# One-hot gate planes built token by token, and gathered rows of h kept in DRAM

## The chip, the cores and the metric

The kernel runs on one core of a Trainium2 chip. The metric is the device time of one launch in microseconds (us). Before the change it is 4618.02 us, the median of 3 runs (4616.85 to 4623.83). All numbers of the trace come from one profiled execution of the same kernel, whose span is 4614.7 us.

## The reference

One encoder layer over 1280 tokens of width 1024 (a prompt of 1024 tokens and a sample of 256): a gated linear attention with a Fourier branch, a layer norm that gives h, and then a channel mixer. Only the channel mixer matters here:

```python
qh = (xb @ w_pq).reshape(t, 8, 2, 128)                       # 8 heads, 2 half queries
s = einsum('thpc,hpkc->thpk', qh, peer_keys)                  # 128 keys for each half
s_top, i_top = top_k(s, 16)
cand = s_top[:, :, 0, :, None] + s_top[:, :, 1, None, :]      # 16 x 16 pairs
cand_idx = i_top[:, :, 0, :, None] * 128 + i_top[:, :, 1, None, :]
best, pos = top_k(cand.reshape(t, 8, 256), 16)
idx = take_along_axis(cand_idx, pos)                          # 8 * 16 = 128 experts a token, of 16384
g = softmax(best).reshape(t, 128)
a = gelu(einsum('td,ted->te', xb, peer_u[idx]))
out = einsum('te,ted->td', g * a, peer_v[idx])
```

## The kernel before

The tokens are 10 tiles of 128. The channel mixer treats them in two ways. The first 6 tiles (DT, 768 tokens, ND) are computed densely: for each token a gate matrix of 128 x 128 experts is built, zero but for the 128 chosen ones, and all 16384 experts are evaluated by matmul and weighted by it. The last 4 tiles (GT) are gathered: rows of experts are fetched by indirect DMA and multiplied with rows of h on VectorE.

The program is a row of stages, one function and one block each. All engines meet at the end of a block. Inside a block every engine runs its own list in order, and the lists are tied by semaphores.

- `mix_norm` (from 1.1 to 1.25 ms of the span) computes h. ScalarE there copies y, which is h in natural layout, into the buffer `h_nat` for the 4 gathered tiles (L862).
- `best_keys` and `best_pairs` (to 1972 us) find the 128 experts and weights of a token. At the end of each tile of `best_pairs`, TensorE transposes three 128 x 128 tiles, the weight g and the two indices i and j (L1332), so that tokens lie along the free dimension. ScalarE copies g to f16 (`g_hi`, L1199) and i, j to `ij` (L1200). VectorE computes the rest `g_lo` (L1303) at the head of the next tile. This is done for all 10 tiles.
- `dense_gates` (1972 to 2348 us) builds the gate matrices. With i, j and g of a token down the 128 partitions (one partition for each chosen expert), the gate matrix is the product of two one-hot planes: `hot_j`[e, n] = (j[e] == n), and `hot_g`[e, n] = g[e] * (i[e] == n), with g in two f16 parts. VectorE builds the planes for 8 tokens at once (OCT), in the layout [128, key, token], so that one instruction handles 128 x 1024 elements: L1404 compares for i, L1407 for j, L1409 and L1410 multiply by g_hi and g_lo. There are 96 such groups. TensorE then does 16 matmuls of 128 x 128 for a group (L1425, L1426), reading each token's plane with a step of 8 elements, both as weights and as the moving operand. ScalarE copies 4 tokens at a time out of PSUM (L1439), and SP stores 32 tokens at a time (2 MB) into `gate_scratch` in DRAM (L1388). The planes have a ring of 3 groups: L1407 waits until TensorE is done with the group 3 earlier. The loop body on each engine is 3 times 64 tokens, with the first and the last 2 bodies outside the loop.
- Before its first evacuation ScalarE copies the gathered rows of h from `h_nat` into the columns of `h_hi` and `h_lo` that belong to the gathered tiles and are no longer needed (L1443, function `h_rows`).
- `experts` (2348 to some 4565 us) and `final_norm` follow.

Of the kernel before, what the change touches and what calls it, by code (L numbers as in the profile page):

```python
# [32 lines left out]
P = 128  # L33
# [5 lines left out]
D = 1024  # L39
# [190 lines left out]
def gated_attention(nc, A, R):  # L230
# [3 lines left out]
    with ExitStack() as c:  # L234
# [26 lines left out]
        consts, z_mm, z_ok, soft_ok, cum_ok, e_ok, gated = [sem("a_" + n) for n in  # L261
            "consts z_mm z_ok soft_ok cum_ok e_ok gated".split()]
        kt_mm, kt_ev, s_mm, s_ev, d_mm, st_ok, o_mm, o_ev = [sem("a_" + n) for n in
            "kt_mm kt_ev s_mm s_ev d_mm st_ok o_mm o_ev".split()]
        ms_mm, rms_ok, rec_ok, o_res, o_hi_ok, o_lo_ok, silu_ok, made, act_in, dve_in = [sem("a_" + n) for n in
            "ms_mm rms_ok rec_ok o_res o_hi_ok o_lo_ok silu_ok made act_in dve_in".split()]
# [42 lines left out]
        def _(act):  # L309
            r_all = R.proj[:, M_R:M_R + 4].rearrange("p a b -> p (a b)")  # L310
            act.activation(r_all, r_all, ACT.Silu).then_inc(silu_ok, 1)
            act.wait_ge(consts, 16 * 5)
# [51 lines left out]
        def _(dve):  # L364
# [9 lines left out]
            chain = [0]  # L374

            def link(ins):

                chain[0] += 1
                ins.then_inc(dve_in, 1)
                dve.wait_ge(dve_in, chain[0])  # L380
# [68 lines left out]
            dve.wait_ge(consts, 16 * 5)  # L449
# [7 lines left out]
        def _(pe):  # L457
            pe.wait_ge(consts, 16 * 5)
# [338 lines left out]
def linker(dve, sem):  # L797

    chain = [0]

    def link(ins):
        chain[0] += 1
        ins.then_inc(sem, 1)
        dve.wait_ge(sem, chain[0])
    return link


def mix_norm(nc, A, R):


    with ExitStack() as c:
# [13 lines left out]
        consts, w_hi_ok, w_lo_ok, mm, ax_ok, y_ok, v_ok, sq_ok, h_ok, t_mm, acc_ok, hi_ok, lo_ok, dve_in = [  # L825
            sem("o_" + n) for n in "consts w_hi_ok w_lo_ok mm ax_ok y_ok v_ok sq_ok h_ok t_mm acc_ok hi_ok lo_ok dve_in".split()]
# [3 lines left out]
        def _(sp):  # L830
# [10 lines left out]
            for t in range(2, TT):  # L841
                sp.wait_ge(y_ok, t - 1)
                sp.dma_start(x[:, t % 2], A["x"][t]).then_inc(x_in[t % 2], 16)

        @block.scalar
        def _(act):
# [8 lines left out]
            for t in range(TT):  # L855
# [5 lines left out]
                if t >= DT:  # L861
                    act.activation(R.h_nat[:, t - DT], y[:, t % 2], ACT.Copy)  # L862
# [5 lines left out]
        def _(dve):  # L868
# [4 lines left out]
            link = linker(dve, dve_in)  # L873
            dve.wait_ge(consts, 48)
# [20 lines left out]
        def _(pe):  # L895
            pe.wait_ge(consts, 48)
# [215 lines left out]
def best_pairs(nc, A, R):  # L1112
# [6 lines left out]
    with ExitStack() as c:  # L1119
# [21 lines left out]
        s_g = sb("b_s_g", [P, D], f32)  # L1141

# [5 lines left out]
        consts, dve_in, dif_ok, exp_ok, gij_ok, t_mm, t_ev, g_lo_ok = [sem("b_" + n) for n in  # L1148
            "consts dve_in dif_ok exp_ok gij_ok t_mm t_ev g_lo_ok".split()]
# [5 lines left out]
        LOOPED = DT // 2  # L1155
        block = c.enter_context(nc.Block())
# [24 lines left out]
        def _(act):  # L1181
# [7 lines left out]
            def tile(t, s, peeled, _):  # L1189
# [3 lines left out]
                else:  # L1193
# [6 lines left out]
                act.activation(R.ij[:, :, bass.ds(t * P, P)], ps[:, s, P:3 * P].rearrange("p (a b) -> p a b", a=2),  # L1200
                               ACT.Copy).then_inc(t_ev, 1)
# [16 lines left out]
        def _(dve):  # L1218
# [9 lines left out]
            dve.wait_ge(consts, 32)  # L1228
# [4 lines left out]
            def tile(t, s, peeled, fetched):  # L1233
                count = [0]

                def link(ins):
                    count[0] += 1
                    ins.then_inc(dve_in, 1)
                    wait_apart(dve, dve_in, LINKS * t + count[0])
# [36 lines left out]
                if not (isinstance(t, int) and t == 0):  # L1276
                    wait_apart(dve, t_mm, t)
# [28 lines left out]
            g_low(TT - 1, (TT - 1) % 2)  # L1306

        @block.tensor
        def _(pe):
            pe.wait_ge(w_lo_ok, KW)  # L1310
            pe.wait_ge(p_lo_ok, 1)
            pe.wait_ge(consts, 32)

            def tile(t, s, peeled, _):
# [12 lines left out]
                last.then_inc(e_mm, 1)  # L1327
                pe.wait_ge(gij_ok, t + 1)
# [20 lines left out]
def dense_gates(nc, A, R):  # L1349
# [3 lines left out]
    with ExitStack() as c:  # L1353
        sb = lambda n, s, d: c.enter_context(nc.sbuf_tensor(n, s, d))
        sem = lambda n: R.stack.enter_context(nc.semaphore(n))
        OCT, RING, HALF_T, QUAD = 8, 3, 32, 4
        BODY = 2 * HALF_T
        row = sb("g_row", [P, NKEYS], f32)
        iota = sb("g_iota", [P, NKEYS, OCT], f16)
        hot_i, hot_j = sb("g_hot_i", [P, NKEYS, OCT], f16), sb("g_hot_j", [P, RING, NKEYS, OCT], f16)  # L1360
        hot_g = sb("g_hot_g", [P, RING, 2, NKEYS, OCT], f16)
        out = sb("g_out", [P, 2, N_GROUPS, HALF_T, I_GROUP], f32)
        ps = c.enter_context(nc.psum_tensor("g_ps", [P, 4, QUAD, NKEYS], f32))
        consts, hot_ok, i_ok, mm, ev = [sem("g_" + n) for n in "consts hot_ok i_ok mm ev".split()]
# [16 lines left out]
        def _(sp):  # L1381
            sp.dma_start(row[:], A["iota"].rearrange("(a n) -> a n", a=1).to_broadcast([P, NKEYS])).then_inc(consts, 16)

# [5 lines left out]
            for h in range(2):  # L1389
                sp.wait_ge(stored[h], 16 * (ND // BODY))  # L1390

        @block.vector
        def _(dve):
            dve.wait_ge(consts, 16)
            dve.tensor_copy(iota[:], row[:].rearrange("p (n a) -> p n a", a=1).to_broadcast([P, NKEYS, OCT])
                            ).then_inc(i_ok, 1)
            dve.wait_ge(i_ok, 1)
# [531 lines left out]
```

## Time and profile before

| what | value |
|---|---|
| median of 3 runs | 4618.02 us |
| span of the profiled execution | 4614.7 us |
| stage `dense_gates`, 1972 to 2348 us of the span | 376 us |
| of it: TensorE busy / VectorE busy / ScalarE busy | 360 / 249 / 119 us |
| instructions of VectorE in it | 386 |
| matmuls in it | 1536 |

A row of the profile names an engine (PE is TensorE, PEld its weight load, DVE is VectorE, ACT is ScalarE, POOL is GpSimd, SP is SyncE; a q behind it means the engine's sequencer), a line of the kernel, the operation, the tile written and the tiles read. Matmuls overlap one another, so a busy time of TensorE is read beside the distance between starts. PEclk is the granted TensorE clock as a share of full speed.

### The profile page before, as it was taken

What the parts mean: (1) busy time and instruction counts of PE and PEld (TensorE: products, weight loads), DVE (VectorE), ACT (ScalarE), POOL (GpSimd) and SP (SyncE); (2) the same over time, 40 slices, a digit from 0 to 9 for tenths busy, and PEclk for the clock granted to TensorE, in tenths of its full rate; (3) what the DMA queues carried; (4) which work ended last, traced back from release to release, by engine and by line L of the source; (5) the groups of instructions that cost most, each with busy time, mean ns of one, the idle gap of its engine ahead of it and who ended that gap; (6) DMA issues with size and microseconds to landing.
All of it is one profiled execution on the core that took longest, in us unless ns stands there. A gap on an engine that the chain in (4) does not pass through costs nothing. (4 is left out here: it accounts for less than half of the span.)

```text
span 4614.7 us, 58881 instructions
## 1 busy us (share of the span) xinstructions
PE 3770.5 (82%) x19550; PEld 2045.0 (44%) x19550; DVE 3353.4 (73%) x5560; ACT 1271.7 (28%) x2566; POOL 989.7 (21%) x1048
## 2 busy tenths in 40 slices
PE   7946667997899233389989999999999999999994
PEld 3525543553455111156644444444444445444442
DVE  1043341222589799976659999999999999999998
ACT  2132132222233111133333333333333323333321
POOL 0000000000000000000024434443444444444444
PEclk9966588998999567655579999999999999999997
DMA  2200012101110100034478898898888888888885
GB/s 87 82 3 0 0 79 101 42 14 64 43 41 26 58 0 0 0 108 134 142 252 327 327 335 316 330 341 320 322 338 330 325 334 331 332 335 330 326 321 191
DMA packets 234207, 852.35 MB, mean 185 GB/s; under 512 B 15952, under 2 KB 115088, under 8 KB 162704
## 3 DMA queue, kind: packets, MB, share of 16 engines
q0 software_dynamic: 73728, 536.90, 30.9%
q1 hardware_dynamic: 160400, 314.42, 19.6%
q8 instruction: 46, 0.75, 0.1%
q14 instruction: 33, 0.27, 0.0%
HBM read 790.45 MB, written 60.82 MB: 184 GB/s over the span
## 5 line engine op out<-in xcount | busy, mean ns | idle before, releaser
L69 PE MATMUL x_ps_v<-x_v_hi,x_w_hi 128*128 128x512 f16 x1536 | 605.8, 394 | 134.5 <-DVE x_w_lo L1648 73.9
L1547 POOL DMA_INDIRECT x_rows<-in_peer_uv,x_index x512 | 589.9, 1152 | 408.1 <-POOL x_index L1544 393.1
L1618 DVE SCALAR_TENSOR_TENSOR acc<-x_rows,x_share,acc 128x1024 f32<-128x1024 f32 x512 | 655.3, 1280 | 0.0
L1702 PE MATMUL x_ps_a<-h_hi,x_u_hi 128*128 128x256 f16 (+1 forms) x2048 | 620.2, 327 | 16.7 <-ACT x_u_hi L1560 16.7
L1703 PE MATMUL x_ps_a<-h_lo,x_u_hi 128*128 128x256 f16 (+1 forms) x2048 | 620.1, 327 | 0.0
L1544 POOL COPY x_index<-expert 128x1 uint32 (+1 forms) x512 | 337.8, 660 | 1260.9 <-DVE acc L1618 868.3
L70 PE MATMUL x_ps_v<-x_v_lo,x_w_hi 128*128 128x512 f16 x1536 | 603.6, 393 | 0.0
L71 PE MATMUL x_ps_v<-x_v_hi,x_w_lo 128*128 128x512 f16 x1536 | 602.2, 392 | 0.0
L1571 ACT ACTIVATE x_dots<-x_dots 128x1 f32<-128x1 f32 x512 | 103.9, 203 | 1333.7 <-DVE x_dots L1636 1333.7
L1208 POOL TENSOR_TENSOR b_hits_iota<-b_hits_iota,top_i 128x2048 f16<-128x2048 f16 x10 | 38.4, 3842 | 1917.8 <-DVE b_hits_iota L1274 1917.8
L1636 DVE CUSTOM_DVE_ANT_0 x_rows<-h_lo,x_rows 128x1024 f32<-128x1024 f32 x256 | 312.5, 1221 | 121.1 <-DMA x_rows<-in_peer_uv,x_index 120.4
L1707 PE MATMUL x_ps_a<-h_hi,x_u_lo 128*128 128x256 f16 (+1 forms) x2048 | 374.6, 326 | 0.0
L1425 PE MATMUL g_ps<-g_hot_g,g_hot_j 128*128 128x128 f16 x768 | 318.4, 415 | 7.6 <-DVE g_hot_g L1410 7.6
L1426 PE MATMUL g_ps<-g_hot_g,g_hot_j 128*128 128x128 f16 x768 | 318.6, 415 | 0.0
L1636 DVE CUSTOM_DVE_ANT_0 x_rows<-h_hi,x_rows 128x1024 f32<-128x1024 f32 x256 | 311.4, 1217 | 4.4 <-DMA x_rows<-in_peer_uv,x_index 4.2
L69 PEld LDWEIGHTS x_ps_v<-x_v_hi,x_w_hi 128*128 128x128 f16 x1536 | 154.4, 101 | 346.8 <-issue 100.9
L1702 PEld LDWEIGHTS x_ps_a<-h_hi,x_u_hi 128*128 128x128 f16 x2048 | 200.7, 98 | 154.4 <-ACT x_u_hi L1560 17.7
L1703 PEld LDWEIGHTS x_ps_a<-h_lo,x_u_hi 128*128 128x128 f16 x2048 | 200.7, 98 | 136.5 <-issue 1.7
L1707 PEld LDWEIGHTS x_ps_a<-h_hi,x_u_lo 128*128 128x128 f16 x2048 | 200.4, 98 | 132.4
L71 PEld LDWEIGHTS x_ps_v<-x_v_hi,x_w_lo 128*128 128x128 f16 x1536 | 155.0, 101 | 196.0 <-issue 26.0
L70 PEld LDWEIGHTS x_ps_v<-x_v_lo,x_w_hi 128*128 128x128 f16 x1536 | 154.7, 101 | 185.4 <-issue 21.9
L1672 DVE SCALAR_TENSOR_TENSOR acc<-x_ps_v,acc 128x1024 f32<-128x1024 f32 x192 | 233.7, 1217 | 2.2 <-PE x_ps_v L71 2.2
(279 smaller groups left out, 6747.9 us busy)
## 6 DMA issues: line engine op xcount, KB each, us to landing
x_u_st<-in_peer_u_t SPq DMA_DIRECT2D x128, 512.0 KB
x_v_st<-in_peer_v SPq DMA_DIRECT2D x128, 512.0 KB
gate_scratch<-g_out SPq DMA_DIRECT2D x24, 2048.0 KB, 8.7
x_gate<-gate_scratch SPq DMA_DIRECT2D x32, 1024.0 KB
x_gate<-gate_scratch SPq DMA_DIRECT2D x32, 512.0 KB, 4.2
m_w_st<-in_w_merge SPq DMA_DIRECT2D x8, 1536.0 KB, 6.4
k_w_st<-in_w_route SPq DMA_DIRECT2D x16, 576.0 KB, 3.7
x_rows<-in_peer_uv,x_index POOLq DMA_INDIRECT x512
```

What stands on the lines that cost most here:

```text
L69: pe.matmul(out, lhs_hi, rhs_hi, start=first, stop=False)
L70: pe.matmul(out, lhs_hi, rhs_lo, start=False, stop=False)
L71: return pe.matmul(out, lhs_lo, rhs_hi, start=False, stop=last)
L1425: pe.matmul(ps[:, q % 4, u], hot_j[:, s, :, t], hot_g[:, s, 0, :, t], start=True, stop=False)
L1426: last = pe.matmul(ps[:, q % 4, u], hot_j[:, s, :, t], hot_g[:, s, 1, :, t], start=False, stop=True)
L1544: pool.tensor_copy(index[:, m % RING:m % RING + 1], R.expert[:, tile, bass.ds(hk, 1)]).then_inc(index_ok, 1)
L1547: pool.indirect_dma_start(rows[:, m % RING], None, uv_all, bass.IndirectOffsetOnAxis(ap=index[:, m % RING:m % RING + 1], axis=0)).then_inc ...
L1618: dve.scalar_tensor_tensor(R.acc[:, DT + tile], rows[:, r, D:2 * D], share[:, s:s + 1], R.acc[:, DT + tile], ALU.mult, ALU.add).then_inc(v ...
L1636: dve.tensor_tensor_reduce(out=rows[:, k % RING, 0:D].rearrange("p (k c) -> p k c", k=KO), in0=h_rows(R, tile), in1=rows[:, k % RING, 0:D] ...
L1702: pe.matmul(out, u_hi[:, e, ko], R.h_hi[:, ko, t], start=ko == 0, stop=False)
L1703: pe.matmul(out, u_hi[:, e, ko], R.h_lo[:, ko, t], start=False, stop=False)
L1707: last = pe.matmul(out, u_lo[:, e, ko], R.h_hi[:, ko, t], start=False, stop=ko == KO - 1)
```

## The change

In `dense_gates` VectorE builds the planes token by token, in the layout [128, token, key] with contiguous keys. Each token takes three `tensor_scalar` instructions of 128 x 128 f16 elements, whose compared index and factor are operands of one value per partition, taken from `ij`, `g_hi` and `g_lo`, which become f32. The plane `hot_i` goes away. The ring is 4 groups, and the loop body is 64 tokens, 11 times. TensorE reads contiguous planes.

```diff
-        OCT, RING, HALF_T, QUAD = 8, 3, 32, 4
+        OCT, RING, HALF_T, QUAD = 8, 4, 32, 4
-        iota = sb("g_iota", [P, NKEYS, OCT], f16)
-        hot_i, hot_j = sb("g_hot_i", [P, NKEYS, OCT], f16), sb("g_hot_j", [P, RING, NKEYS, OCT], f16)
-        hot_g = sb("g_hot_g", [P, RING, 2, NKEYS, OCT], f16)
+        iota = sb("g_iota", [P, NKEYS], f16)
+        hot_j = sb("g_hot_j", [P, RING, OCT, NKEYS], f16)
+        hot_g = sb("g_hot_g", [P, RING, OCT, 2, NKEYS], f16)
-        TURNS = 3
+        TURNS = 1
@@ SP of dense_gates, behind the load of g_row and ahead of the stores
+            for tile in range(GT):
+                sp.dma_start(h_rows(R, tile), R.h_dram[tile].rearrange("p (k c) -> p k c", k=KO)).then_inc(h_in, 16)
@@ VectorE of dense_gates
-                    toks = bass.ds(BODY * n + OCT * o, OCT)
-                    each = lambda ap: ap.rearrange("p (a t) -> p a t", a=1).to_broadcast([P, NKEYS, OCT])
-                    dve.tensor_tensor(hot_i[:], iota[:], each(R.ij[:, 0, toks]), ALU.is_equal).then_inc(i_ok, 1)
                     if not first or o >= RING:
                         dve.wait_ge(mm, 2 * (NO * n + o - RING + 1))
-                    dve.tensor_tensor(hot_j[:, s], iota[:], each(R.ij[:, 1, toks]), ALU.is_equal)
-                    dve.wait_ge(i_ok, NO * n + o + 2)
-                    dve.tensor_tensor(hot_g[:, s, 0], hot_i[:], each(R.g_hi[:, toks]), ALU.mult)
-                    dve.tensor_tensor(hot_g[:, s, 1], hot_i[:], each(R.g_lo[:, toks]), ALU.mult).then_inc(hot_ok, 1)
-                    dve.wait_ge(hot_ok, NO * n + o + 1)
+                    for u in range(OCT):
+                        tok = bass.ds(BODY * n + OCT * o + u, 1)
+                        dve.tensor_scalar(hot_j[:, s, u], iota[:], R.ij[:, 1, tok], None, ALU.is_equal)
+                        dve.tensor_scalar(hot_g[:, s, u, 0], iota[:], R.ij[:, 0, tok], R.g_hi[:, tok], ALU.is_equal, ALU.mult)
+                        last = dve.tensor_scalar(hot_g[:, s, u, 1], iota[:], R.ij[:, 0, tok], R.g_lo[:, tok],
+                                                 ALU.is_equal, ALU.mult)
+                    last.then_inc(hot_ok, 1)
@@ TensorE of dense_gates
-                        pe.matmul(ps[:, q % 4, u], hot_j[:, s, :, t], hot_g[:, s, 0, :, t], start=True, stop=False)
-                        last = pe.matmul(ps[:, q % 4, u], hot_j[:, s, :, t], hot_g[:, s, 1, :, t], start=False, stop=True)
+                        pe.matmul(ps[:, q % 4, u], hot_j[:, s, t], hot_g[:, s, t, 0], start=True, stop=False)
+                        last = pe.matmul(ps[:, q % 4, u], hot_j[:, s, t], hot_g[:, s, t, 1], start=False, stop=True)
@@ ScalarE of dense_gates
-            for tile in range(GT):
-                act.activation(h_rows(R, tile), R.h_nat[:, tile].rearrange("p (k c) -> p k c", k=KO), ACT.Copy)
```

`h_nat` goes away. In `mix_norm` SP stores y of the 4 gathered tiles to DRAM, behind its loads of x, and waits for these stores at the end; VectorE waits for the store of a tile before it writes the same half of y two tiles later. In `dense_gates` SP loads the rows back.

```diff
@@ mix_norm
+            for t in range(DT, TT):
+                sp.wait_ge(h_ok, t + 1)
+                sp.dma_start(R.h_dram[t - DT], y[:, t % 2]).then_inc(h_out[t % 2], 16)
+            for s in range(2):
+                sp.wait_ge(h_out[s], 16 * GT // 2)
-                if t >= DT:
-                    act.activation(R.h_nat[:, t - DT], y[:, t % 2], ACT.Copy)
+                if t >= DT + 2:
+                    dve.wait_ge(h_out[t % 2], 16 * ((t - DT) // 2))
@@ ScalarE of best_pairs
+                if fetched:
+                    return
                 wait_apart(act, t_mm, t + 1)
-                act.activation(R.g_hi[:, bass.ds(t * P, P)], ps[:, s, 0:P], ACT.Copy, scale=GSCALE)
-                act.activation(R.ij[:, :, bass.ds(t * P, P)], ps[:, s, P:3 * P]..., ACT.Copy).then_inc(t_ev, 1)
+                act.activation(g_16[:], ps[:, s, 0:P], ACT.Copy, scale=GSCALE).then_inc(g_16_ok, 1)
+                act.activation(R.ij[:, :, bass.ds(t * P, P)], ps[:, s, P:3 * P]..., ACT.Copy)
+                wait_apart(act, g_16_ok, t + 1)
+                act.activation(R.g_hi[:, bass.ds(t * P, P)], g_16[:], ACT.Copy).then_inc(t_ev, 1)
@@ VectorE of best_pairs
-                if isinstance(t, int) and t == 0:
+                if isinstance(t, int) and (t == 0 or t > DT):
                     pass
                 else:
                     g_low(t - 1, 1 - s)
...
-            g_low(TT - 1, (TT - 1) % 2)
@@ TensorE of best_pairs
+                if fetched:
+                    return
```

So `best_pairs` leaves out the transposes, ScalarE's copies and `g_low` for the 4 gathered tiles (`fetched`), and turns g back into f32 for the others. The rest of the diff lets several stages share one semaphore for their constants and one for VectorE's chain of dependent instructions, with the counts carried on; the waits stand where they stood.

## Rows read from the trace of the kernel before

**Rows 1.** Busy time in stretches: length, busy us of each engine (instructions), PEclk, DMA share, GB/s.
```profile
1972.00:2348.00 376.00, 360.17 (x1536) 223.59 (x1536) 248.79 (x386) 118.70 (x196) 0.00 (x0) 0.50 0.47 134
```

**Rows 2.** Waits in dense_gates: who for whom, total us, times, longest us.
```profile
ACT g_out L1439 <- PE g_ps L1426: 248.3, 192, 4.4
DVE g_hot_j L1407 <- PE g_ps L1426: 93.0, 91, 1.1
```

**Rows 3.** Timeline of dense_gates: start us, us, instruction; first group, a loop's return, last evacuation.
```profile
1975.30 0.70 DVE L1395 CAST g_iota<-g_row 128x1024 f16<-128x1024 f32 x1 [3.23 <-DMA g_row<-in_iota]
1976.03 0.69 DVE L1404 TENSOR_TENSOR g_hot_i<-g_iota,ij 128x1024 f16<-128x1024 f16 x1
...
2090.17 0.69 DVE L1404 TENSOR_TENSOR g_hot_i<-g_iota,ij 128x1024 f16<-128x1024 f16 x1 [0.62 <-DVE g_hot_g L1410]
...
2338.12 0.42 PE L1425 MATMUL g_ps<-g_hot_g,g_hot_j 128*128 128x128 f16 x1
2338.35 0.41 PE L1426 MATMUL g_ps<-g_hot_g,g_hot_j 128*128 128x128 f16 x1
...
2338.80 0.60 ACT L1439 ACTIVATE g_out<-g_ps 128x512 f32<-128x512 f32 x1 [1.27 <-PE g_ps L1426]
```

**Rows 4.** VectorE instructions of 128 elements without a per-partition operand, timeline and one line.
```profile
1664.64 0.22 DVE L1269 TENSOR_SCALAR b_part<-b_pos 128x128 uint32<-128x128 uint32 x1
1664.78 0.22 DVE L1270 TENSOR_SCALAR b_part<-b_pos 128x128 uint32<-128x128 uint32 x1
...
L1303 DVE SCALAR_TENSOR_TENSOR g_lo<-b_ps,g_hi x10: 291/292/292, 1605.6 to 1971.8; 128x128 f16<-128x128 f32 x6, 128x128 f32 x4
```

**Rows 5.** Lines with per-partition operands (L430, L1618 one, L792 two), L1672 none: ns min/median/max.
```profile
L430 DVE SCALAR_TENSOR_TENSOR a_state<-a_state,a_cum,a_ps_d x44: 346/348/349, 318.9 to 540.6; 128x128 f32<-128x128 f32 x44
L1618 DVE SCALAR_TENSOR_TENSOR acc<-x_rows,x_share,acc x512: 1269/1280/1345, 2380.5 to 4560.5; 128x1024 f32<-128x1024 f32 x171
L1672 DVE SCALAR_TENSOR_TENSOR acc<-x_ps_v,acc x192: 1208/1218/1226, 2402.2 to 4553.7; 128x1024 f32<-128x1024 f32 x192
L792 DVE TENSOR_SCALAR o_y<-o_y,o_mv x10: 811/814/814, 1139.7 to 1239.9; 128x1024 f32<-128x1024 f32 x10
```

**Rows 6.** Timeline of VectorE in experts, around a per-partition operand.
```profile
2380.51 1.28 DVE L1618 SCALAR_TENSOR_TENSOR acc<-x_rows,x_share,acc 128x1024 f32<-128x1024 f32 x1
2381.71 1.22 DVE L1667 SCALAR_TENSOR_TENSOR x_v_lo<-x_v_st,x_v_hi 128x1024 f16<-128x1024 f32 x1
2382.84 1.08 DVE L1659 TENSOR_TENSOR x_w<-x_g_act,x_gate 128x512 f32<-128x512 f32 x1
```

**Rows 7.** Sequencer of VectorE: a register operation of L1404, and two short instructions of L1253.
```profile
L1404 DVEq FUSED_REGOPS  x69: 57/57/82, 2003.3 to 2265.8; - x69
...
1651.96 0.07 DVE L1253 MATCH_VALUE_LOAD b_pos<-b_best,b_cand 128x8 f32 x1
1652.02 0.42 DVE L1253 FIND_INDEX8 b_pos<-b_best,b_cand 128x8 uint32<-128x256 f32 x1
```

**Rows 8.** Busy time in a stretch of contiguous 128-column matmuls of best_keys, columns as in Rows 1.
```profile
1399.12:1400.80 1.68, 1.68 (x33) 1.68 (x30) 1.45 (x13) 1.44 (x2) 0.00 (x0) 1.00 0.65 261
```

**Rows 9.** DMA issues: KB each, median us to landing.
```profile
gate_scratch<-g_out SPq DMA_DIRECT2D x24, 2048.0 KB, 8.7
o_x<-in_x SPq DMA_DIRECT2D x10, 512.0 KB, 3.5
```

**Rows 10.** Timeline of VectorE between two gathered tiles of best_pairs.
```profile
1848.25 0.28 DVE L1294 SCALAR_TENSOR_TENSOR expert<-b_gij 128x128 uint32<-128x128 f32 x1
...
1849.89 0.29 DVE L1303 SCALAR_TENSOR_TENSOR g_lo<-b_ps,g_hi 128x128 f16<-128x128 f32 x1 [1.36 <-ACT ij L1200]
1850.10 2.28 DVE L1247 TENSOR_TENSOR b_cand<-top_v 128x2048 f32<-128x2048 f32 x1
```

**Rows 11.** Timeline of the last tile of mix_norm and the next stage's first load.
```profile
1243.25 1.06 ACT L862 ACTIVATE h_nat<-o_y 128x1024 f32<-128x1024 f32 x1 [3.60 <-DVE o_y L794]
1246.33 1.22 DVE L878 TENSOR_TENSOR h_lo<-o_ps_t,h_hi 128x1024 f16<-128x1024 f32 x1 [1.98 <-ACT h_hi L865]
```

More of the change, by code:

```diff
@@ L373, in _ @@
             dve.wait_ge(made, 2)
[L374 to L380, printed above, removed]
+            link = linker(dve, R)
             def sums(u, dr):
@@ L794, in layer_norm_steps, with linker @@
     return dve.tensor_tensor(y, y, shift, ALU.add)
-def linker(dve, sem):
-    chain = [0]
+def linker(dve, R):
     def link(ins):
-        chain[0] += 1
-        ins.then_inc(sem, 1)
-        dve.wait_ge(sem, chain[0])
+        R.dve_links += 1
+        ins.then_inc(R.dve_in, 1)
+        dve.wait_ge(R.dve_in, R.dve_links)
     return link
@@ L1147, in best_pairs @@
         ps_p = c.enter_context(nc.psum_tensor("b_ps_p", [P, D], f32))
[L1148 to L1149 removed]
+        dif_ok, exp_ok, gij_ok, t_mm, t_ev, g_lo_ok = [sem("b_" + n) for n in
+            "dif_ok exp_ok gij_ok t_mm t_ev g_lo_ok".split()]
+        g_16_ok = sem("b_g_16_ok")
         iota_ok, hits_ok, picked_ok = sem("b_iota_ok"), sem("b_hits_ok"), sem("b_picked_ok")
@@ L1155, in best_pairs @@
         LOOPED = DT // 2
+        consts, consts_all = R.consts, R.consts_in + 16 * 2
+        R.consts_in = consts_all
+        linked, dve_in = R.dve_links, R.dve_in
+        R.dve_links += LINKS * TT
         block = c.enter_context(nc.Block())
@@ L1187, in _, with tile @@
                     act.activation(p_hi[:], p_st, ACT.Copy).then_inc(p_hi_ok, 1)
-            def tile(t, s, peeled, _):
+            def tile(t, s, peeled, fetched):
                 wait_apart(act, e_mm, t + 1)
@@ L1238, in link @@
                     ins.then_inc(dve_in, 1)
-                    wait_apart(dve, dve_in, LINKS * t + count[0])
-                if isinstance(t, int) and t == 0:
+                    wait_apart(dve, dve_in, LINKS * t + (linked + count[0]))
+                if isinstance(t, int) and (t == 0 or t > DT):
                     pass
@@ L1311, in _, with tile @@
             pe.wait_ge(p_lo_ok, 1)
-            pe.wait_ge(consts, 32)
-            def tile(t, s, peeled, _):
+            pe.wait_ge(consts, consts_all)
+            def tile(t, s, peeled, fetched):
                 if not peeled:
@@ L1390, in _ @@
                 sp.wait_ge(stored[h], 16 * (ND // BODY))
+            sp.wait_ge(h_in, 16 * GT)
         @block.vector
         def _(dve):
[L1394 to L1397, printed above, removed]
+            dve.wait_ge(consts, consts_all)
+            dve.tensor_copy(iota[:], row[:]).then_inc(iota_ok, 1)
+            dve.wait_ge(iota_ok, 1)
             def body(n, turn, first):
@@ L1742, in final_norm @@
         stats, mv = sb("n_stats", [P, 2, 2, 6], f32), sb("n_mv", [P, 2, 4], f32)
-        consts, v_ok, sq_ok, scaled, y_ok, dve_in, stored = [sem("n_" + n) for n in
-            "consts v_ok sq_ok scaled y_ok dve_in stored".split()]
+        v_ok, sq_ok, scaled, y_ok, stored = [sem("n_" + n) for n in
+            "v_ok sq_ok scaled y_ok stored".split()]
+        consts, consts_all = R.consts, R.consts_in + 16 * 2
+        R.consts_in = consts_all
         block = c.enter_context(nc.Block())
@@ L1826, in build @@
             R.expert, R.soft = right("expert", [P, GT, P], u32), right("soft", [P, GT, P], f32)
-            rows = ExitStack()
-            R.h_nat = rows.enter_context(nc.sbuf_tensor("h_nat", [P, GT, D], f32, side="right"))
             mix_norm(nc, A, R)
@@ L1839, in build @@
                 dense_gates(nc, A, R)
-            rows.close()
             experts(nc, A, R)
```

55 lines of the change are left out of this document (33 added, 22 removed).

## The prediction, made before the changed kernel was run

> **What bounds the kernel now.** I read the stages first. The page's slices show TensorE's clock at half speed and VectorE at five to seven tenths around 2000 to 2350 us, so I asked for the busy times of `dense_gates` alone. TensorE is busy 360 of 376 us, VectorE 249 with 386 instructions, ScalarE 119, and the granted clock is 0.50, which is 1.2 GHz [rows 1]. The waits say the same from the other side: VectorE waits 91 times, 93.0 us in all, for TensorE to give a ring place back, and ScalarE always waits for TensorE [rows 2]. So the stage goes at TensorE's pace. Two successive matmuls start 0.23 us apart [rows 3], and 16 of them make a group of 8 tokens: 3.74 us. From VectorE's first compare at 1976.03 to the end of the last evacuation at 2339.40 it is 363.4 us [rows 3], or 0.473 us a token over 768 tokens. That last number is the one to beat. VectorE needs 249 / 768 = 0.32 us a token now, so it has slack of a third.
>
> What does the distance of 0.23 consist of? Contiguous 128-column matmuls in `best_keys` go 30 in 1.68 us at a granted clock of 1.00, 0.056 us each [rows 8]. At half that clock it would be 0.11. The other 0.12 us is thus what the step of 8 elements costs in reading weights and operand. The change takes it away.
>
> **TensorE's side.** With contiguous planes a group needs 16 x 0.11 = 1.8 us at the low clock (3.74 if nothing improves). ScalarE needs 2 x 0.60 = 1.2 us a group [rows 3]. A store of 32 tokens takes 8.7 us [rows 9], 2.2 us a group. None of these sets the pace if VectorE takes longer, and the question becomes what 24 small instructions cost where 4 large ones stood.
>
> **VectorE's side.** Three terms make an instruction.
> 1. A fixed part. A `tensor_scalar` of 128 elements of 4 bytes takes 0.220 us, and the next one starts 0.14 us after it [rows 4]. The cast of 1024 elements takes 0.70 us [rows 3]. The slope is 0.48 / 896 = 0.53 ns an element, 0.068 us for 128, and the fixed part is 0.152 us. The next instruction starts about 0.08 us before the end (0.22 against 0.14; 1.28 against 1.20 for L1618 [rows 6]).
> 2. The stream. One input of 4 bytes costs 0.53 ns an element. Two inputs of 4 bytes cost (1.218 - 0.292) / 896 = 1.03 ns [rows 4, 5]. Two inputs of 2 bytes cost what one of 4 does (0.69 for 1024 [rows 3]). All three read 8 bytes in 1.04 ns. One input of 2 bytes is not in the trace. By bytes it costs 0.034 us for 128 elements, by elements 0.068. I take 0.034, since bytes explain all three rows, and keep 0.068 for the range.
> 3. The per-partition operands. L430 has one, 128 elements and one input in PSUM, and takes 0.348 us; L1303 has none and takes 0.292 [rows 4, 5]. L1618 has one and takes 1.280, L1672 none and 1.218 [rows 5]. So one costs 0.06 us. It isn't hidden in the overlap: behind L1618 the next instruction starts after 1.20 us, behind L1667 of the same size after 1.13 [rows 6]. L792 has two: 0.814 us for 1024 elements of 4 bytes, less 0.152 and 0.544, leaves 0.12 [rows 5]. Two cost twice as much as one. Bounds are 0 (the read hides under the instruction in front, when that is as short as here) and these 0.06 and 0.12.
>
> Start to start, the compare for j (one operand) is 0.152 + 0.034 + 0.06 - 0.08 = 0.166 us, and each of the two for g (two operands) 0.226. A token takes 0.166 + 2 x 0.226 = 0.618 us, and 768 tokens take 474.6 us. That is above today's 0.473 a token. The old instructions paid the fixed part 4 times for 8 tokens and no operand; the new ones pay it 24 times, with 40 operands.
>
> The Trainium skill, "VectorE: DVE Perf Modes", the section on the TRN2 errata, speaks against the change: many small tiles pay the fixed latency each, and it advises at least 512 elements. Its formula of 58 cycles + elements / mode, however, has no term for operands; with the fourfold mode that its tier table gives `tensor_scalar` on 16-bit data it makes 94 ns an instruction, and 216 us for the 2304 of them, an estimate from that page. By its formula the stage would be faster, by the rows slower. For the 4-byte case it gives 0.13 us where the trace has 0.14, so the two differ in the operands alone.
>
> Can the sequencer feed this? A loop body computes addresses in registers: 0.057 us for such an operation, and two instructions that need none start 0.06 us apart [rows 7]. A token has 5 operands whose place depends on the loop: 5 x 0.04 to 0.057 + 3 x 0.06 = 0.38 to 0.47 us. It is below 0.618 and runs ahead of the engine, so I count nothing; it is the floor where operands turn out free. If address work is not hidden at all, the token is 0.9 us or more; I give that no more than the upper tail.
>
> **The sum for the stage.** 474.6 us of VectorE. The loop now returns 10 times, with 0.62 us of idle before the first instruction each time [rows 3]; before, TensorE's pace covered it. That is 6 us. After the last group 16 matmuls of 0.11, then 0.45 from the last start to the evacuation and its 0.60: 3 us [rows 3]. Together 483.6 against 363.4: +120.2 us. The cast of the comparison row shrinks from 1024 to 128 elements, -0.5 us.
>
> **The other parts.**
> - `best_pairs`: between two gathered tiles VectorE now goes from L1294 at 1848.25 to L1247 at 1850.10 by way of transposes, ScalarE and L1303 [rows 10]. Without these L1247 starts some 0.2 us behind L1294, which saves 1.6 us, three times, and once more at the end of the stage: -6.5 us. For the 6 dense tiles one more ScalarE copy of 128 elements (0.3 us) stands before L1303's wait: +1.6 us. VectorE is on the path there, so both count. Net -4.9 us.
> - `mix_norm`: the copy into `h_nat` (1.06 us, 4 times [rows 11]) stands beside VectorE's chain, save behind the last tile, where it delays `h_hi` and L878 by at most 1 us. In its place SP stores 512 KB from 1243.25 on. A load of that size lands in 3.5 us [rows 9], about 1246.8, before the stage's last instruction ends at 1247.55 [rows 11]. Both ends are within 1 us; I take 0. The store sits behind the x loads on SP, which wait only for earlier tiles. VectorE's new wait for a store comes two tiles (over 20 us) after it.
> - `dense_gates`, the rows of h: 4 loads of 512 KB stand on SP ahead of the first gate store. They take at most 4 x 3.5 = 14 us, and the first 32 tokens need 20 us, so the store isn't late. ScalarE loses 4 copies from its head that ended before its first evacuation. 0 both.
> - The shared semaphores wait at the same places: 0.
>
> Sum: +120.2 - 0.5 - 4.9 = +114.8 us on a span of 4614.7. The runs' median stands 3.3 us above the span, so the forecast is 4618.0 + 115 = 4733 us.
>
> **The rivals.**
> - *The stream goes by elements, not by bytes.* 0.034 more on each of 2304 instructions: +78 us, 4811 us. Against it: bytes explain every row.
> - *A second operand is read together with the first.* 0.06 less on 1536 instructions: -92 us, 4641 us. L792 speaks against it, though it is one line and its operands were written just before.
> - *Operands hide under the instruction in front* (the other side). Then 0.106 us an instruction, 0.32 a token, and the sequencer's 0.41 becomes the pace: 315 + 9 us, the stage is 39 us shorter, and the whole is 4573 us; 4502 if the sequencer runs fast too. It decides as soon as more than 0.15 of the 0.30 us of operands of a token is hidden. For it: no row shows short instructions with operands back to back. Against it: L1618, whose start is followed by its full 1.20 us. The skill's formula named above would come out on this side.
> - *The planes' step isn't what costs TensorE its 0.12 us*, so its 0.23 stays. Under the forecast it changes nothing (3.74 against 4.94 a group); under the rival before it the stage stays at today's pace and the time is 4613 us.
>
> **Chances.** Forecast 0.65, by elements 0.12, second operand free 0.07, operands hidden 0.13 (and the pace staying at TensorE's 0.03). The range 4620 to 4830 leaves the last two out. The likeliest case alone has 4700 to 4765, from 0.01 us either way on an instruction and 10 us for the loop. Faster by over 0.2% 0.14, within 0.2% 0.04, slower 0.82; 0.2% is about what a measurement of this kernel can tell.
>
> **What would show it.** Each step has its mark in the profile after: `dense_gates` some 495 us long, with VectorE instructions at a duration near 0.25 and 0.31 us and starts 0.17 and 0.23 apart; TensorE waiting for VectorE once a group, its matmuls 0.11 apart at the low clock; VectorE never waiting for TensorE; ScalarE and the stores with slack. `best_pairs` 5 us shorter, `experts` unchanged. It is wrong if the compare with two operands starts its successor in 0.15 us or less, if register operations stand between the instructions of a token, or if stores of gates queue.

## The result and the profile after

| | before | after |
|---|---|---|
| time, median of 4 runs each on one chip, us | 4617.44 (4606.21 to 4623.83) | 4731.31 (4728.09 to 4735.10) |
| ratio, 95% interval | | 1.0245 (1.0227 to 1.0263) |
| span of the profiled execution, us | 4614.7 | 4726.2 |

The change makes the kernel 2.45% slower, +113.9 us; the profiled executions differ by 111.5. The stretches of the kernel after, from the first load of each stage to the first of the next (columns as in [rows 1]): `best_keys` with `best_pairs`, `dense_gates`, `experts`.

```profile
1246.45:1964.47 718.02, 389.74 (x2250) 206.28 (x2250) 626.21 (x2166) 138.97 (x181) 38.42 (x10) 0.77 0.07 23
1964.47:2456.30 491.83, 181.12 (x1536) 155.87 (x1536) 468.52 (x2305) 114.62 (x192) 0.00 (x0) 0.50 0.38 108
2456.30:4673.49 2217.19, 2063.73 (x10752) 1059.01 (x10752) 2045.08 (x2496) 716.34 (x1793) 906.09 (x1024) 0.97 0.87 325
```

The same cuts in the kernel before give 724.53, 376.34 and 2213.36 us. So `dense_gates` is 115.5 us longer, the stretch before it 6.5 us shorter, and `experts` 3.8 us longer. In the second row the roles have changed against [rows 1]: TensorE fell from 360.17 to 181.12 us with the same 1536 matmuls, VectorE rose from 248.79 to 468.52 us, with 2305 instructions for 386. The granted clock is 0.50 in both, though TensorE is busy nearly all of the stage before and well under half of it after.

The waits of the kernel after in this stage (us in all, times, longest), answering to [rows 2]:

```profile
ACT g_out L1455 <- PE g_ps L1442: 388.4, 192, 30.0
...
PE g_ps L1441 <- DVE g_hot_g L1425: 341.9, 96, 49.6
PEld g_ps L1441 <- issue: 19.5, 6, 3.3
DVE g_hot_j L1423 <- issue: 8.2, 10, 1.1
```

VectorE's 91 waits for TensorE are gone, and TensorE waits for VectorE instead, once for each of the 96 groups. The last row is VectorE's only other delay: 10 times, 8.2 us, in which it waited for nothing that the profile shows ("issue"). VectorE's timeline after shows one token, and one return of the loop:

```profile
2085.70 0.30 DVE L1425 TENSOR_SCALAR g_hot_g<-g_iota,ij,g_lo 128x128 f16<-128x128 f16 x1
2086.73 0.25 DVE L1423 TENSOR_SCALAR g_hot_j<-g_iota,ij 128x128 f16<-128x128 f16 x1 [0.73 <-issue]
...
2100.12 0.24 DVE L1423 TENSOR_SCALAR g_hot_j<-g_iota,ij 128x128 f16<-128x128 f16 x1
2100.29 0.30 DVE L1424 TENSOR_SCALAR g_hot_g<-g_iota,ij,g_hi 128x128 f16<-128x128 f16 x1
2100.51 0.30 DVE L1425 TENSOR_SCALAR g_hot_g<-g_iota,ij,g_lo 128x128 f16<-128x128 f16 x1
2100.73 0.24 DVE L1423 TENSOR_SCALAR g_hot_j<-g_iota,ij 128x128 f16<-128x128 f16 x1
```

Read the starts, not the durations: 2100.12, .29, .51, .73. Over all 768 tokens their medians are 0.163, 0.223 and 0.223 us apart, 0.609 us a token. At the return the next start comes 1.03 us later in place of 0.22. TensorE's timeline, after its wait for the group:

```profile
2101.48 0.29 PE L1441 MATMUL g_ps<-g_hot_g,g_hot_j 128*128 128x128 f16 x1 [2.98 <-DVE g_hot_g L1425]
...
2101.66 0.32 PE L1441 MATMUL g_ps<-g_hot_g,g_hot_j 128*128 128x128 f16 x1
2101.77 0.31 PE L1442 MATMUL g_ps<-g_hot_g,g_hot_j 128*128 128x128 f16 x1
```

Its matmuls now start 0.107 us apart (median) where [rows 3] has 0.23. TensorE is twice as fast, and waits.

### The profile page after: what moved, and what is told of

Read it like the earlier page. It is cut to its first block and busy times, and to the rows that moved or that the text cites. A ratio compares the mean times of both kernels' runs of the same rounds, so it can differ in the third digit from the quotient of the medians.

```text
span 4726.2 us, 62633 instructions
## 1 busy us (share of the span) xinstructions
PE 3590.0 (76%) x19538; PEld 1972.4 (42%) x19538; DVE 3571.3 (76%) x7476; ACT 1265.1 (27%) x2556; POOL 968.1 (20%) x1048
## 5 line engine op out<-in xcount | busy, mean ns | idle before, releaser
L1561 POOL DMA_INDIRECT x_rows<-in_peer_uv,x_index x512 | 576.2, 1125 | 408.1 <-POOL x_index L1558 393.1
L1441 PE MATMUL g_ps<-g_hot_g,g_hot_j 128*128 128x128 f16 x768 | 170.9, 310 | 341.9 <-DVE g_hot_g L1425 341.9
L1441 PEld LDWEIGHTS g_ps<-g_hot_g,g_hot_j 128*128 128x128 f16 x768 | 109.4, 145 | 367.4 <-DVE g_hot_g L1425 347.9
L1425 DVE TENSOR_SCALAR g_hot_g<-g_iota,ij,g_lo 128x128 f16<-128x128 f16 x768 | 233.9, 305 | 0.0
```

What stands on the lines that cost most here:

```text
L1425: last = dve.tensor_scalar(hot_g[:, s, u, 1], iota[:], R.ij[:, 0, tok], R.g_lo[:, tok], ALU.is_equal, ALU.mult)
L1441: pe.matmul(ps[:, q % 4, u], hot_j[:, s, t], hot_g[:, s, t, 0], start=True, stop=False)
L1561: pool.indirect_dma_start(rows[:, m % RING], None, uv_all, bass.IndirectOffsetOnAxis(ap=index[:, m % RING:m % RING + 1], axis=0)).then_inc ...
```

## The experiments

Five kernels test the terms of an instruction and the loop's return, on the kernel after. Three take the change apart on the kernel before. Then the planes are laid out in other ways. Ratios are to the kernel before on the same chip, with 95% intervals. Times of different experiments come from different chips, on which the kernel before took 4617 to 4627 us, so compare them by their ratios. In the runs with constant or fixed operands and with 128 consecutive elements for TensorE the planes are not those of the tokens; the numbers of instructions, matmuls and stores stay.

**No per-partition operand.**
```diff
-dve.tensor_scalar(hot_j[:, s, u], iota[:], R.ij[:, 1, tok], None, ALU.is_equal)
-dve.tensor_scalar(hot_g[:, s, u, 0], iota[:], R.ij[:, 0, tok], R.g_hi[:, tok], ...)
+dve.tensor_scalar(hot_j[:, s, u], iota[:], float(3 * u + o), None, ALU.is_equal)
+dve.tensor_scalar(hot_g[:, s, u, 0], iota[:], float(5 * u + o), 0.5, ...)   # g_lo's: 0.001
```


> The changed kernel with constants of the instruction in place of all five per-partition operands of a token (the planes are then not those of the tokens; the counts of instructions, matmuls and stores stay). Theory (the fixed part, the stream by bytes, and 0.06 us for each per-partition operand): starts 0.10 us apart, 0.31 us a token, 240 us for 768 tokens, so the whole is 225 us shorter than the changed kernel, about 4505. Rival 1, many small instructions cost it whatever their operands are: no change, 4731. Rival 2, the sequencer's register work is what a token costs: the same gain as the theory, since these go as well; the run with fixed addresses tells the two apart.

Measured: 4497.32 us, ratio 0.9742 (0.968 to 0.9803). VectorE's timeline of this kernel, the same three lines:

```profile
2100.03 0.18 DVE L1423 TENSOR_SCALAR g_hot_j<-g_iota 128x128 f16<-128x128 f16 x1
2100.14 0.17 DVE L1424 TENSOR_SCALAR g_hot_g<-g_iota 128x128 f16<-128x128 f16 x1
2100.24 0.18 DVE L1425 TENSOR_SCALAR g_hot_g<-g_iota 128x128 f16<-128x128 f16 x1
```

Starts are 0.102 us apart, so 2304 instructions take 235 us, and `dense_gates` takes 250.5. The operands, with the register work for their addresses, are the difference between a kernel 2.6% faster and one 2.5% slower than before. The run with fixed addresses below keeps the operands, drops the register work and keeps the starts of 0.163 and 0.223 us, so it is the operands. The gain would be larger still, but `experts` took 2235.0 us in this profile against 2213.4 before, for a reason that was not looked for. The Trainium skill, "VectorE: DVE Perf Modes", in its section on the TRN2 errata, has 58 cycles + elements / mode, which makes 0.094 us with the fourfold mode, an estimate from that page. The trace agrees within a tenth when there is no operand (0.102), and not with one (0.163) or two (0.223).

**One of the two operands of g's planes.**
```diff
-... R.ij[:, 0, tok], R.g_hi[:, tok], ALU.is_equal, ALU.mult)
+... R.ij[:, 0, tok], 0.5, ALU.is_equal, ALU.mult)   # g_lo's: 0.001
```


> The changed kernel with a constant factor in place of g_hi and g_lo, so that each of the three instructions of a token has one per-partition operand (the planes hold no weights of tokens). Theory, each operand costs 0.06: starts 0.163 us apart for all three, 0.12 us a token less, -92 us, 4639. Rival, a second operand is free: no change, 4731. Rival, two operands switch the engine to a slower mode of streaming: starts as in the one-operand case too, so it is told apart by the run with the wide input.

Measured: 4639.80 us, ratio 1.0055 (1.0039 to 1.0071).

```profile
2100.00 0.24 DVE L1425 TENSOR_SCALAR g_hot_g<-g_iota,ij 128x128 f16<-128x128 f16 x1
2100.16 0.24 DVE L1423 TENSOR_SCALAR g_hot_j<-g_iota,ij 128x128 f16<-128x128 f16 x1
```

All starts are 0.163 apart. With 0.102 and 0.223 that makes a straight line: 0, 1 and 2 operands cost 0, 0.061 and 0.121 us. Neither is hidden under the instruction in front, and the second is as dear as the first. So two rivals fall, "a second operand is read together with the first" and "operands hide under the instruction in front". The stage is 391.1 us long from the first compare to the last evacuation, 88.0 less than after.

**The comparison row in f32.**
```diff
-iota = sb("g_iota", [P, NKEYS], f16)
+iota = sb("g_iota", [P, NKEYS], f32)
```


> The changed kernel with its comparison row as f32 instead of f16 (the output planes stay f16, the result is the same). Theory, the stream costs 0.034 us for 128 elements of 2 bytes and 0.068 of 4 bytes: 0.034 more on each of 2304 instructions, +78 us, 4809. Rival, the stream goes by elements and is 0.068 already, the fixed part or the operands being smaller than taken: no change, 4731.

Measured: 4798.56 us, ratio 1.0394 (1.0341 to 1.0447).

```profile
2099.80 0.27 DVE L1423 TENSOR_SCALAR g_hot_j<-g_iota,ij 128x128 f16<-128x128 f32 x1
2099.99 0.33 DVE L1424 TENSOR_SCALAR g_hot_g<-g_iota,ij,g_hi 128x128 f16<-128x128 f32 x1
2100.25 0.33 DVE L1425 TENSOR_SCALAR g_hot_g<-g_iota,ij,g_lo 128x128 f16<-128x128 f32 x1
```

Every start moved out by 0.033 us (0.196 and 0.256), for an input of twice the bytes and the same 128 elements. For this instruction the stream goes by bytes; the rival "by elements" falls. The step is the same 0.033 us with one operand and with two, so a second operand does not slow the stream either, which was the last rival to 0.061 us an operand. The whole came 10 us below the 4809 expected. The stage grew by 72.3 us and not by 78, mostly because its returns of the loop lose less, as the next experiment shows.

**Addresses that need no register, and no loop.** One kernel reads its operands at fixed places of the body in place of `bass.ds(BODY * n + ...)`; the other, with the right operands, has the whole stage unrolled.
```diff
-tok = bass.ds(BODY * n + OCT * o + u, 1)
+tok = slice(OCT * o + u, OCT * o + u + 1)
...
-TURNS = 1
+TURNS = 11
```


> The changed kernel with the per-partition operands always taken from the first 64 tokens, so that their addresses need no register (the planes of later tokens are those of the first 64). Theory, register work runs ahead of the engine: token distance unchanged at 0.61 us, the whole 4731 within 5 us. Rival, register work stands between the instructions of a token: up to 3 operations of about 0.06 us a token less, down to 4590.

> The changed kernel with a loop body of 11 times 64 tokens, run once, so that no loop of dense_gates returns. Theory: the ten returns cost 0.8 to 1.2 us each on VectorE, which is the pace here, so 9 us less, 4722. Rival, fetching ten times the code costs more than the returns: 4731 or above.

Measured: 4724.73 us, ratio 1.0234 (1.0186 to 1.0283), with fixed places; 4718.73 us, ratio 1.0211 (1.019 to 1.0232), unrolled. The lines of L1423 in this stage (busy us, mean ns, then idle before it), after, with fixed places, unrolled:

```profile
L1423 DVE TENSOR_SCALAR g_hot_j<-g_iota,ij 128x128 f16<-128x128 f16 x768 | 188.0, 245 | 8.3 <-issue 8.2
```
```profile
L1423 DVE TENSOR_SCALAR g_hot_j<-g_iota,ij 128x128 f16<-128x128 f16 x768 | 185.2, 241 | 0.0
```
```profile
L1423 DVE TENSOR_SCALAR g_hot_j<-g_iota,ij 128x128 f16<-128x128 f16 x768 | 198.9, 259 | 0.0
```

Both have the same starts as after (0.163, 0.223, 0.223) and no idle time at all. From the first compare to the last evacuation they take 470.0 and 470.1 us, after 479.1. So the address work costs nothing within a body, and what is lost are some 9 us at the 10 returns. The medians alone could not show this: the intervals of both ratios overlap that of the changed kernel. The unrolled kernel has no register work on VectorE either, so it does not tell the return from the addresses.

What does a return cost? The sequencer's own rows tell. L1389 (L1387 in the kernel with stepped weights below) is the loop: the branch, then the first register operation behind it. One return of the kernel after, then one of that kernel, which also takes its operands through registers:

```profile
L1389 DVEq COMPARE_BRANCH  x1: 63/63/63, 2163.3 to 2163.3; - x1
L1389 DVEq FUSED_REGOPS  x1: 85/85/85, 2166.1 to 2166.1; - x1
```
```profile
L1387 DVEq COMPARE_BRANCH  x1: 56/56/56, 2090.5 to 2090.5; - x1
L1387 DVEq FUSED_REGOPS  x1: 74/74/74, 2090.7 to 2090.7; - x1
```

Behind the branch VectorE's sequencer stands still for 2.7 to 3.1 us in three kernels: after, one operand, and f32 row. In those with fixed or no operands, in the one with stepped weights and in the kernel before it goes on after 0.23 to 0.27 us, with register addresses in the last two. So the addresses behind a return are not what costs. What goes with the long stop is the length of VectorE's loop body: the trace has 394 instructions of it after, sequencer's included, and 330 with one operand, but 202 with fixed operands, 196 with stepped weights and 245 in the kernel before. No run changed the length alone, so the reason stays open.

The engine hides most of the stop, because 10 or 11 instructions have still to start when the branch comes. The shorter they are, the less they hide: a return loses 0.8 to 1.2 us of VectorE's time after, 1.2 to 1.6 us with one operand and 0.4 to 0.5 us with the f32 row.

**TensorE's step, operand by operand.** The planes stay as before; TensorE reads 128 consecutive elements in place of every eighth, once as weights, once as moving operand (`flat` stands for a rearrange of the plane to one row).
```diff
-pe.matmul(ps[:, q % 4, u], hot_j[:, s, :, t], hot_g[:, s, 0, :, t], ...)
+pe.matmul(ps[:, q % 4, u], flat(hot_j[:, s])[:, P * t:P * (t + 1)], hot_g[:, s, 0, :, t], ...)   # weights
+pe.matmul(ps[:, q % 4, u], hot_j[:, s, :, t], flat(hot_g[:, s, 0])[:, P * t:P * (t + 1)], ...)   # moving
```


> The kernel before, with TensorE taking its weights from 128 adjacent elements of hot_j instead of with a step of 8 (so they are not the plane of the token); the moving operand keeps its step. If the 0.12 us that the step costs a matmul lies in the weight load: matmuls 0.11 apart, VectorE becomes the bound at 0.33 us a token, about 4505. If it lies in the moving operand: no change, 4617. If each has a share, in between.

> The kernel before, with the moving operand of each matmul taken from 128 adjacent elements of hot_g and the weights with their step. The mirror of the run before: about 4505 if the cost lies in the moving operand, 4617 if it lies in the weight load.

Measured: weights 4606.66 us, ratio 0.9971 (0.9959 to 0.9984); moving operand 4507.31 us, ratio 0.9758 (0.9737 to 0.978). TensorE's timelines, weights first:

```profile
2150.31 0.41 PE L1425 MATMUL g_ps<-g_hot_g,g_hot_j 128*128 128x128 f16 x1
2150.54 0.41 PE L1426 MATMUL g_ps<-g_hot_g,g_hot_j 128*128 128x128 f16 x1
```
```profile
2150.42 0.31 PE L1425 MATMUL g_ps<-g_hot_g,g_hot_j 128*128 128x128 f16 x1
2150.53 0.31 PE L1426 MATMUL g_ps<-g_hot_g,g_hot_j 128*128 128x128 f16 x1
```

The medians are 0.227 us with contiguous weights, 0.107 with a contiguous moving operand, and 0.234 in the kernel before. Of the 0.127 us that contiguous planes save, all is the moving operand's. Contiguous weights alone save 0.007 to 0.008 us a matmul, which the time shows too (4606.66, 11 us less); once the moving operand is contiguous their step of 16 bytes costs nothing but at the first matmul of a group (the next one starts after 0.121 us, in the kernel after 0.081). With that the stage of the kernel before is bound by VectorE:

```profile
1970.90:2238.70 267.80, 180.22 (x1536) 157.94 (x1536) 240.52 (x385) 118.16 (x196) 0.00 (x0) 0.53 0.66 189
```

**All of the change but its planes.** `dense_gates` makes its planes as before, from f16 g and key numbers; tiles of h through DRAM, shared semaphores and shorter `best_pairs` as in the change.

> The change without its planes: dense_gates as before (four large tensor_tensor instructions a group, stepped reads), but the gathered rows of h through DRAM, no transposes and copies for gathered tiles, shared semaphores; g, i and j stay f16, so the extra copy of g is left out too. Theory: best_pairs 6.5 us shorter, nothing else moves: 4611. Rival: the loads of h in front of the gate stores, or the stores at the end of mix_norm, cost what best_pairs gains: 4617.

Measured: 4614.76 us, ratio 0.9998 (0.9987 to 1.0009), 12 runs against 23. The stretch of `best_keys` and `best_pairs`:

```profile
1246.30:1964.40 718.10, 391.80 (x2250) 207.25 (x2250) 626.47 (x2166) 137.89 (x175) 38.52 (x10) 0.77 0.07 23
```

718.1 us, as after (718.0), against 724.5: the 6.4 us are real in the trace. The median moved by 2.5 us only, and in this profile `experts` was 3.2 us longer than in that of before. The times can't tell the gain from none, nor from 5 us, and the 6.5 us expected (a ratio of 0.9986) lie just outside their interval. The rival, that the loads of h cost this gain in `dense_gates`, has no row for it: that stage is 376.6 us long, before 376.3.

**Stepped weights, contiguous moving operand.** g goes on the plane of j, which becomes the weights, built by three large instructions for 8 tokens as before; the plane of i is contiguous, one `tensor_scalar` a token.
```diff
+dve.tensor_tensor(hot_j[:, o % 2], iota[:], each(R.j_16[:, toks]), ALU.is_equal)
+for u in range(OCT):
+    dve.tensor_scalar(hot_i[:, s, u], keys[:], R.i_32[:, tok], None, ALU.is_equal)
+dve.tensor_tensor(hot_g[:, s, 0], hot_j[:, o % 2], each(R.g_hi[:, toks]), ALU.mult)
+dve.tensor_tensor(hot_g[:, s, 1], hot_j[:, o % 2], each(R.g_lo[:, toks]), ALU.mult)
...
+pe.matmul(ps[:, q % 4, u], hot_g[:, s, 0, :, t], hot_i[:, s, t], start=True, stop=False)
```


> The weight g moves to the j plane, and roles change: the planes g * (j == n) are built as before with three large tensor_tensor instructions a group and serve as stepped weights; the plane (i == n), one operand, is built token by token with contiguous keys and is the moving operand. Result as in the reference. Side changes as in the changed kernel. From the runs before: VectorE 3 x 0.605 + 8 x 0.163 = 3.12 us a group, 0.39 a token, TensorE 0.11 a matmul; stage 313 us against 363.4, best_pairs -5: 4562. Rival, the step in the weights costs as well once the moving operand is contiguous (the run with contiguous weights alone gained 10 us): TensorE at 0.13, still hidden, same time.

Measured: 4551.70 us, ratio 0.9841 (0.9819 to 0.9863). Matmuls 0.107 apart. VectorE's starts are 0.602 for a large instruction and 0.163 for a small one: 3 x 0.602 + 8 x 0.163 = 3.11 us a group, 299 us for 96; from the first compare to the last evacuation the stage took 301.2. The expectation had 313, and 4562 for the whole, which on this chip, 10 us slower, would be some 4571: the price of an instruction was right, and no return of this loop costs anything.

**A smaller step, large instructions kept.** The planes of 8 tokens become [tokens / W, key, W], so that TensorE's step is W elements. All else is as before.
```diff
-hot_g = sb("g_hot_g", [P, RING, 2, NKEYS, OCT], f16)
+hot_g = sb("g_hot_g", [P, RING, 2, OCT // W, NKEYS, W], f16)   # hot_i, hot_j, iota likewise
-pe.matmul(..., hot_j[:, s, :, t], hot_g[:, s, 0, :, t], ...)
+pe.matmul(..., hot_j[:, s, t // W, :, t % W], hot_g[:, s, 0, t // W, :, t % W], ...)
```
With W = 2, a step of 4 bytes:

> The kernel before with its planes laid out as [4 pairs, key, 2 tokens] instead of [key, 8 tokens], so that VectorE keeps its four large instructions a group and TensorE reads with a step of 2 elements (4 bytes) instead of 8. If the cost of the moving operand goes with the width of the step and a step of 4 bytes is free: VectorE bound, stage 255 us, 4508. If every step but 1 costs the same: 4617. If VectorE can't take two elements at a time from rows of 2: 1.14 us an instruction, 0.57 us a token, 4690.

With W = 4, a step of 8 bytes:

> The same with [2 fours, key, 4 tokens], a step of 4 elements (8 bytes) for TensorE. It places the cost between steps: 4508 if 8 bytes are free too, 4617 if they cost what 16 do, and in between if the cost grows with the step. VectorE as in the kernel before or, if rows of 2 are what slows it, better than with pairs.

Measured: 4518.25 us, ratio 0.9771 (0.9748 to 0.9794), and 4513.52 us, ratio 0.9753 (0.9732 to 0.9774). VectorE's timeline with W = 2, then TensorE's with W = 4:

```profile
2100.34 0.68 DVE L1411 TENSOR_TENSOR g_hot_g<-g_hot_i,g_lo 128x1024 f16<-128x1024 f16 x1
2101.17 0.69 DVE L1405 TENSOR_TENSOR g_hot_i<-g_iota,ij 128x1024 f16<-128x1024 f16 x1
2101.78 0.68 DVE L1408 TENSOR_TENSOR g_hot_j<-g_iota,ij 128x1024 f16<-128x1024 f16 x1
```
```profile
2149.08 0.30 PE L1427 MATMUL g_ps<-g_hot_g,g_hot_j 128*128 128x128 f16 x1
2149.20 0.30 PE L1426 MATMUL g_ps<-g_hot_g,g_hot_j 128*128 128x128 f16 x1
```

The matmuls are 0.107 us apart (median) with a step of 4 bytes, 0.118 with 8 and 0.234 with 16, all where the granted clock was 0.50. VectorE takes 0.60 us an instruction whatever the order. Both kernels are bound by it: 2.63 us a group, of which 0.22 is the start of L1405, 0.83 behind L1411 in place of 0.61. From the first compare to the last evacuation the stage is 254.7 and 254.9 us long, 255 expected.

**The best of these together.** Pairs, the side changes, and the plane of i held twice, so that the wait of that 0.22 us goes.
```diff
+hot_i = sb("g_hot_i", [P, 2, OCT // W, NKEYS, W], f16)
+if not first or o >= 2:
+    dve.wait_ge(hot_ok, NO * n + o - 1)
+dve.tensor_tensor(hot_i[:, o % 2], iota[:], each(R.ij[:, 0, toks]), ALU.is_equal).then_inc(i_ok, 1)
```


> The planes in pairs of tokens, with hot_i held twice, so that VectorE waits for its own result of two groups earlier and not for the one just written, and the side changes of the changed kernel (gathered rows through DRAM, no transposes for gathered tiles). Result as in the reference. VectorE in the pairs kernel: 2.63 us a group, 0.22 of it idle at its own wait; without it 2.41 us, 0.30 a token, 231 us and a stage of 235 to 240; the stores need 209 us and stay hidden. 18 us for the wait, 5 for best_pairs: 4495. Rival, the stores of 2 MB queue and set the pace at 0.275 to 0.3 us a token: 4500 to 4518.

Measured: 4483.96 us, ratio 0.9717 (0.9695 to 0.974), the fastest here, 5.2% below the changed kernel. Its VectorE and its stage:

```profile
2100.22 0.68 DVE L1427 TENSOR_TENSOR g_hot_g<-g_hot_i,g_lo 128x1024 f16<-128x1024 f16 x1
2100.83 0.68 DVE L1421 TENSOR_TENSOR g_hot_i<-g_iota,ij 128x1024 f16<-128x1024 f16 x1
2101.43 0.68 DVE L1424 TENSOR_TENSOR g_hot_j<-g_iota,ij 128x1024 f16<-128x1024 f16 x1
```
```profile
1964.40:2210.80 246.40, 160.76 (x1536) 138.49 (x1536) 231.98 (x385) 112.26 (x192) 0.00 (x0) 0.62 0.75 214
```

VectorE's starts are 0.60 us apart throughout, and it is busy 232 of 246 us: a group of 2.41 us is what its four instructions take. The stores don't set the pace. From the first compare to the last evacuation the stage is 233.2 us long, 235 to 240 expected, and the whole 11 us below the 4495 expected.

## Why the prediction was right

4733 us was forecast, 4731 measured, by the steps named. That the two are 2 us apart is in part luck: single terms were off by up to 4 us and cancel.

- *Who binds.* TensorE's 360 us became 181, VectorE's 249 became 469, as forecast. Matmuls 0.107 apart, 0.11 forecast. The 0.12 us of the step were put down to reading weights and operand; they are the moving operand's.
- *A token.* 0.609 us, 0.618 forecast: 467.5 us over 768 tokens for 474.6. The terms were a fixed part less overlap of 0.072 (0.069 by experiment: 0.102 less 0.033 of stream), the stream of 0.034 (0.033) and 0.06 an operand (0.061). The bound "operands cost nothing" is out: without them the same kernel gives 4497, a stage of 237.6 us against 479.1.
- *The sequencer.* No cost within a body: right, though VectorE issues 3 register operations a token and not 5. Returns: 9 us, 6 forecast. The mechanism of this term was not the one assumed. The 0.62 us of idle time in [rows 3] is no fixed price of a return: 0.14 of it stands ahead of every L1404, which waits for VectorE's own result (0.83 us between the starts, 0.69 long). The kernel before has a short stop behind its branch, 0.24 to 0.27 us, and that wait lets nothing queue up to hide it; the kernel after has a stop of 2.7 to 3.1 us with ten instructions queued. That the two prices are near each other is luck, 3 us in the sum.
- *The stage.* 479.1 us, 483.6 forecast; its stretch +115.5, +119.7 forecast.
- *`best_pairs`.* -6.5 us, -4.9 forecast. The term for the second ScalarE copy was mis-sized: for a dense tile VectorE's wait ahead of g_low grew from 1.96 to 2.08 us, 0.1 to 0.2 in all six and not 0.3, hence 0.9 us together and not 1.6. In the stretch as a whole even that doesn't show: without the copy it is 718.1 us, with it 718.0. The timelines of one such tile, before and after:

```profile
1686.93 0.29 DVE L1303 SCALAR_TENSOR_TENSOR g_lo<-b_ps,g_hi 128x128 f32 x1 [1.96 <-ACT ij L1200]
```
```profile
1685.19 0.29 DVE L1314 SCALAR_TENSOR_TENSOR g_lo<-b_ps,g_hi 128x128 f32 x1 [2.08 <-ACT g_hi L1212]
```

- *h through DRAM.* The store lands in 2.6 us. The loads take longer than the 3.5 us forecast and are still beside the path:

```profile
h_scratch<-o_y SPq DMA_DIRECT2D x4, 512.0 KB, 2.6
h_hi<-h_scratch SPq DMA_DIRECT2D x2, 512.0 KB, 5.7
h_lo<-h_scratch SPq DMA_DIRECT2D x2, 512.0 KB, 7.2
```

- *What the sum did not hold.* `experts` +3.8 us, and -1.4 ahead of `best_keys`, of which 0.9 stands there before `mix_norm` begins. Over the profiles of this study the stretch of `experts` was 2208.7 to 2227.9 us long with the same instructions (2235.0 in the run without operands), so 3.8 lies within its variation; no cause was looked for. With these, -4.2 in the stage and -1.6 in `best_pairs`, the forecast of +114.8 comes to the measured 111.5.

The rival "operands hidden" gave 4502 us for a change without operands' cost, and the kernel without operands measured 4497. Its condition was false, and the nearness of its price is luck: that kernel's stage was 16 us shorter than the rival's sum of some 253 us, and its `experts` 22 us longer than before. Whether the sequencer could have fed free operands (the rival's 0.41 us a token) was not tried, since that run dropped the register work too; with one operand and 2 register operations a token it kept up with 0.49 us a token. Left open is the share of the shared semaphores; they were not tried alone.

## What to carry to other kernels

Price a small instruction by the distance of two starts, as fixed part plus stream plus per-partition operands: here 0.07 + 0.033 + 0.061 for each. Splitting a large instruction pays its fixed part and operands again for every piece, which cost 0.609 us a token against 0.30 in the large form. Count the instructions of a loop body as well, register work included, and look at what the sequencer does behind the branch: here bodies of up to 248 went on in a quarter of a microsecond, bodies of 330 and 394 stood for some 3 us. Before a layout is rebuilt to take a step away from TensorE, find which operand and how large a step costs: a new order of the same large instructions gave TensorE all of its gain, and cost VectorE nothing.

## What the runs showed of the hardware

- A matmul of 128 columns in f16 at a granted clock near 0.50 (1.2 GHz) started every 0.107 us with a moving operand contiguous or at a step of 4 bytes, 0.118 at 8 bytes and 0.234 at 16. Weights at a step of 16 bytes left the median at 0.107 with a contiguous moving operand, and cost 0.007 us with a stepped one.
- In the last kernel TensorE went at 1.00 in part of the stage: its matmuls with a step of 4 bytes then started 0.057 us apart, as the contiguous ones of [rows 8] (0.056).

```profile
2149.37 0.22 PE L1441 MATMUL g_ps<-g_hot_g,g_hot_j 128*128 128x128 f16 x1
2149.42 0.22 PE L1442 MATMUL g_ps<-g_hot_g,g_hot_j 128*128 128x128 f16 x1
```

- The mean granted clock of that stage was 0.62, with VectorE setting the pace. It was 0.50 in the changed kernel, where TensorE waited 3 us of every 5, and 0.50 in the kernel before, where it was busy 360 of 376 us.
- The Trainium skill, "SBUF — State Buffer", under "Door 1: The DMA port swizzle", says that reads within one 16-byte line go at full bandwidth, if two or more hit the line. By that 8 bytes is the last step of f16 that is free. The runs agree for the moving operand in the main: 8 bytes cost 0.011 us over the contiguous 0.107, 16 bytes 0.127. Its gloss that bf16 may stride by 8 for free does not hold for f16 as moving operand here: that step is the 0.234. For the weights no such limit shows, 16 bytes left the median at 0.107.
- Behind a loop's branch VectorE's sequencer stood still for 2.7 to 3.1 us where the body had 330 or 394 instructions, and for 0.23 to 0.27 us where it had 196 to 248, with and without register addresses. With 10 or 11 small instructions queued, 0.4 to 1.6 us of the long stop were lost at each return, the more the shorter these instructions were.
